# A decoder step: two batches of page keys turned ahead of the first output group, two batches of page values asked for after x is back

**Profile.** One profiled execution on the slowest core, in us unless ns is written; L12 is line 12 of the kernel. 1 busy time (PEld: TensorE's weight loads), 2 busy tenths in 40 slices (PEclk: granted clock), 3 DMA queues, 4 the chain that ended last, 5 costly groups with the idle time before them and its releaser, 6 DMA issues.

```text
span 1649.5 us, 20694 instructions
## 1 busy us (share of the span) xinstructions
PE 1502.7 (91%) x8388; PEld 650.7 (39%) x8388; DVE 619.6 (38%) x1142; ACT 284.3 (17%) x646; POOL 48.4 (3%) x62
## 2 busy tenths in 40 slices
PE   7999999898999989799999989889889889889996
PEld 3544554554444655533333333233323323323322
DVE  2056885353230532633333233233223322423325
ACT  3114335451210321200000000000010000000002
POOL 3000000001010000000000000000000000000000
PEclk9999999999999999889999999999999999999999
DMA  7311220459371278479999999999999999999994
GB/s 239 137 57 52 83 99 14 166 198 335 128 259 52 77 274 336 141 303 428 426 428 428 428 429 427 427 429 428 428 428 428 429 428 427 429 428 427 430 427 192
DMA packets 70077, 500.06 MB, mean 303 GB/s; under 512 B 6960, under 2 KB 7520, under 8 KB 45568
## 3 DMA queue, kind: packets, MB, share of 16 engines
q1 hardware_dynamic: 59136, 468.47, 69.0%
q0 software_dynamic: 7760, 23.92, 4.1%
q10 hardware_dynamic: 3120, 6.82, 1.1%
HBM read 491.97 MB, written 11.14 MB: 305 GB/s over the span
## 4 chain that ended last, share of the span: by engine, by line
PE 64%; DMA 25%; DVE 6%; ACT 4%; issue 1%; SPq 0%; ACTq 0%; DVEq 0%; POOLq 0%
PE psum L2684 17%; DMA r_h<-w 11%; PE psum L2123 10%; DMA ring<-w 9%; PE psum L2109 8%; PE psum L2699 7%; PE psum L2747 6%; PE psum L2218 3%; DMA r_mix<-w 2%; PE psum L2658 1%; PE psum L2094 1%; ACT r_c L1264 1%; DVE ring L1471 1%; PE psum L2469 1%; PE psum L2486 1%
## 5 line engine op out<-in xcount | busy, mean ns | idle before, releaser
L2684 PE MATMUL psum<-ring,r_c 128*64 128x512 f32 x1504 | 340.5, 599 | 20.2 <-DMA ring<-w 19.0
L2747 PE MATMUL psum<-ring,r_c 128*64 128x512 f32 x768 | 172.5, 597 | 32.6 <-ACT r_c L1277 21.4
L2684 PEld LDWEIGHTS psum<-ring,r_c 128*64 128x64 f32 x1504 | 104.6, 137 | 243.5 <-issue 215.2
L1988 DVE TENSOR_TENSOR r_x<-r_x,psum 128x1024 f32<-128x1024 f32 x64 | 78.0, 1221 | 264.4 <-PE psum L2699 264.3
L2109 PE MATMUL psum<-r_h,ring 128*128 128x512 f32 x320 | 140.9, 600 | 1.9 <-ACT r_h L905 1.9
L1272 ACT ACTIVATE r_c<-psum 128x512 f32<-128x512 f32 x32 | 19.1, 598 | 597.1 <-PE psum L2684 597.1
L2699 PE MATMUL psum<-r_c,early 64*128 64x512 f32 x496 | 119.4, 608 | 0.0
L2006 DVE TENSOR_SCALAR r_c<-r_c 128x512 f32<-128x512 f32 x32 | 13.5, 422 | 277.8 <-ACT r_c L1272 277.8
L2123 PE MATMUL psum<-ring,r_h 128*128 128x512 f32 x256 | 111.5, 594 | 1.1 <-DMA ring<-w_in 1.1
L2008 DVE RECIPROCAL r_c<-r_c 128x512 f32<-128x512 f32 x32 | 107.3, 3353 | 1.1
L2747 PEld LDWEIGHTS psum<-ring,r_c 128*64 128x64 f32 x768 | 52.3, 137 | 136.2 <-issue 90.3
(11 more groups left out here) (380 smaller groups left out, 1452.6 us busy)
## 6 DMA issues: line engine op xcount, KB each, us to landing
ring<-w SPq DMA_DIRECT2D x141, 2048.0 KB, 33.1
r_mix<-w SPq DMA_DIRECT2D x24, 2048.0 KB, 32.1
r_h<-w SPq DMA_DIRECT2D x24, 2048.0 KB, 31.6
ring<-w_in SPq DMA_DIRECT2D x6, 2048.0 KB, 10.2
ring<-cache_mem_v SPq DMA_DIRECT2D x8, 1024.0 KB, 10.1
ring<-cache_mem_k POOLq DMA_DIRECT2D x8, 1024.0 KB, 7.1
ring<-cache_moba_v SPq DMA_DIRECT2D x24, 256.0 KB, 6.6
ring<-w_xk SPq DMA_DIRECT2D x2, 2048.0 KB, 7.7
```

Of the source, the lines that this page charges most:

```text
L1988: return dve.tensor_tensor(x, x, psum_t[:, bank:bank + 2, :].rearrange("p a n -> p (a n)"), ALU.add)
L2684: ins = pe.matmul(psum[2 + 2 * u + m][CAP * half:CAP * (half + 1), :], xT[:, k, CAP * u:CAP * (u + 1)], (first_row(2 + m, kk) if first els ...
L2747: ins = pe.matmul(psum[7][CAP * half:CAP * (half + 1), :], heT[u][:, k % 4, CAP * (k // 4):CAP * (k // 4 + 1)], moe_place(place)[:, kk, 51 ...
```

**Timings so far.**

| what | value |
|---|---|
| time, median of 3 | 1653.86 us (1653.48 to 1657.52) |
| the profiled execution: its own time, its span | 1651.47 us, 1649.5 us |
| mean granted clock of PE | 0.987 |
| busy: PE, DVE, ACT | 1502.7 us (91%), 619.6 us (38%), 284.3 us (17%) |
| chain that ended last: PE, DMA, DVE, ACT | 64%, 25%, 6%, 4% of the span |
| DMA in the last 22 of 40 slices | mostly 427 to 430 GB/s, all tenths at 9 until the last slice |
| page keys, one DMA of 256 KB | 4.2 us to land (for two of the three key buffers) |
| page values, one DMA of 256 KB | 6.6 us to land |

**Computes.**

```python
def _layer(x, s0, moba_fn, mem_k, mem_v, ...):
    h = _rmsnorm(x, g_mix)
    proj = h @ w_in                                   # hq hf hi hg mq mk mv
    ...
    o, s_new = _hgrn2_chunked(q, kh, logf, hi, s0)    # recurrent heads; s_new is an output
    o = _rmsnorm(o, hg_norm) * silu(hg)
    att = moba_fn(mq, mk4, mv4)                       # samples: over keys and values in pages
    x = x + concatenate([o, att]) @ w_out             # called x1 in the kernel
    x = x + _cross_attn(_rmsnorm(x, g_cross), mem_k, mem_v, w_xq, w_xo)      # x2
    x = x + _hmoe(_rmsnorm(x, g_ffn), ...)            # 32 experts
...
kp = pool_k[pt].reshape(-1, MB_HEADS, MB_DIM)         # 4 pages of 128 keys for each sample
vp = pool_v[pt].reshape(-1, MB_HEADS, MB_DIM)
```

**Modification.** PE, ACT, DVE and the list of jobs turn the keys of samples 2 and 3 ahead of `rows_summed(0, 0)`, and PE computes `scores(0)` ahead of both. DVE normalises the samples' heads ahead of its first addition to x. SP asks for the keys of samples 3 and 4 ahead of the values of samples 3 and 2; for the values of samples 0 and 1 it waits until the first half of x is back, and asks after the keys of sample 5.

```diff
@@ plan_jobs
     all_of("V", "Us", range(8))
+    keys_turned("KT", 2)
+    keys_turned("KT", 3)
     add("V", "x1", 0, 0)
-    keys_turned("KT", 2)
     add("V", "x1", 0, 1)
     add("A", "hgT", NT)
-    keys_turned("KT", 3)
     add("V", "Sn", 0)
@@ SP
             key_pages(2)
+            J.wait_filled(sp, "KT", 0, 3)
+            key_pages(3)
+            J.wait_filled(sp, "KT", 1, 3)
+            key_pages(4)
             sp.wait_ge(s0_in, 16)
             value_pages(3)
             sp.wait_ge(out_memk[1], 16)
             value_pages(2)
-            J.wait_filled(sp, "KT", 0, 3)
-            key_pages(3)
-            J.wait_filled(sp, "KT", 1, 3)
-            key_pages(4)
-            J.wait_filled(sp, "hgT", NT - 1)
-            value_pages(0, 1)
             for b in (5, 6, 7):
                 J.wait_filled(sp, "KT", b - 3, 3)
                 key_pages(b)
+                if b == 5:
+                    J.wait_filled(sp, "hgT", NT - 1)
+                    sp.wait_ge(xr_in[0], 16)
+                    value_pages(0, 1)
                 if b == 6:
                     weights("o1")
@@ ACT
             keys_turned(2)
+            keys_turned(3)
             turn_heads(NT)
-            keys_turned(3)
             sample_exps(0)
@@ DVE
                 sample_states(n)
+            keys_turned(2)
+            keys_turned(3)
+            sample_heads_normed()
             dve.wait_ge(xr_in[0], 16)
             add_rows("x1", 0, 0)
-            keys_turned(2)
             add_rows("x1", 0, 1)
-            sample_heads_normed()
-            keys_turned(3)
             sample_probs(0)
@@ PE
             sample_states(range(8))
+            pe.wait_ge(qx_done, 1)
+            scores(0)
+            keys_turned(2)
+            keys_turned(3)
             J.wait_emptied(pe, "OT", NT - 1)
             J.wait_emptied(pe, "hgT", NT - 1)
             rows_summed(0, 0)
-            keys_turned(2)
-            pe.wait_ge(qx_done, 1)
-            scores(0)
             rows_summed(0, 1)
             turn_heads(NT)
-            keys_turned(3)
             scores(2)
```

**Predicted.** The prediction took PE to bound the kernel where the change acts, with one hole: 6.97 + (3.37 - 1.91) + 0.88 = 9.3 us gained, 1.5 given back, net 7.8, so 1646.2 us, between 1643.5 and 1650.5 in 8 of 10 cases.

**Effect.** Faster: a run takes 0.57% less time than it did.

| | before | after |
|---|---|---|
| time, median | 1654.8 us (1653.48 to 1657.52, 4 runs) | 1646.24 us (1645.27 to 1646.48, 4 runs) |
| ratio | | 0.9943, 95% interval 0.9924 to 0.9961 |
| profiled execution: its own time, its span | 1651.47, 1649.5 us | 1645.27, 1643.4 us |
| mean granted clock of PE | 0.987 | 0.988 |
| busy PE, DVE, ACT | 1502.7, 619.6, 284.3 us | 1503.0, 619.4, 284.0 us |

The medians differ by 8.6 us, 0.52%. The ratio, here and in the experiments, is an estimate from all executions of both kernels and not the quotient of the medians (0.9948 here); it says 0.57%. The engines are busy as long as before; a wait of PE is gone.

A forecast was written before the change was run, and what follows sets the result against it.

The forecast's parts named there:

- The hole goes: After the second output group, PE's 6.97 us wait for DVE to normalise the samples' heads was to vanish.
- a short wait of 1.5 us: Before the first output group, PE waits until DVE, updating states until 377.05 us, empties the keys' bank; 1.5 us given back.
- The other work only changes place: Beyond the net 7.8 us, all on the path, the rest of the moved work was to cost or gain nothing.
- as their banks are emptied late: Sample 3's key transposes take 3.37 us against 1.91 for sample 2 because of late-emptied banks; the change takes this away.
- x back about 6 us sooner: Without the values' 2 MB on the queues, x returns at perhaps 386 us instead of 392.4.
- the slower case: x no earlier than 392.4 us, values near 419: PE waits 13 us, time about 1659 us; slower by over 0.3%: 0.04.
- The end should move by the same amount: Behind the changed stretch, loads wait for PE events and experts' weights start when PE sets, so the net 7.8 us carries through.

**Why the prediction was right, and where it was not.**

The forecast was 1646.2 us, and 1646.24 us were measured. The main cause is the one it named: PE stood 6.97 us behind the second output group, because DVE, which had to normalise the samples' heads and to empty PSUM banks, stood in its list at the first addition to x, 21.4 us after the states' matmuls end. The change puts 5.7 us of PE's work ahead of the two output groups and lets DVE do all that PE needs before it waits for x. PE's waits between the states' matmuls and the third output group fall from 6.97 + 0.88 to 1.1 us, and that group starts 23.2 us after those matmuls instead of 31.4: 8.2 us sooner, where 7.8 were forecast. Single steps:

- The hole goes, and a short wait of 1.5 us is paid ahead for it: right in its size. The first output group was expected 7.2 us after the states' matmuls and came at 7.1. The place was another: the forecast put this wait in front of the output group, for a bank of keys that DVE had to copy out, but PE waited 0.39 + 0.32 + 0.38 us inside the transposes of sample 3's keys, for banks that DVE's updates of the states still held, and the output group behind them did not wait. Both parts of DVE's and PE's new order are needed: with the heads alone normalised first, PE still stood 4.34 us, for the bank that the first addition to x empties; with the keys turned ahead but the heads behind x, 2.52 us were left.
- "The other work only changes place": this took the keys of sample 3 as being there in time, and gave their earlier request no price. With the new order of PE, ACT and DVE but SP's requests as before, PE stood 3.98 us for these keys, and 4.4 of the 8.2 us were gained; with SP's requests alone reordered the kernel took 1655.25 us, beside 1654.17 us of before. The total was right because the change makes both together.
- The transposes behind the hole took 3.37 us instead of 1.91 "as their banks are emptied late": wrong in its cause, right in its size. The granted clock was 0.50 from 396 to 398 us. With the hole filled by transposes that compute nothing, and the banks as before, they took 1.91 us at a granted clock of 1.00. The Trainium skill, page TensorE: Matmul & The Clock Gate, Part 1, says that idleness takes PE's clock to half and activity releases it; this trace agrees, with 0.50 behind 6.97 us of idle and 1.00 where the hole was filled.
- x back about 6 us sooner without the 2 MB of values on the queues: wrong, and of no consequence. x was back after 21.3 us, as in all the kernels tried (21.3 to 21.6), and with the values of samples 0 and 1 asked for early, without the wait for x, the changed kernel took 1645.98 us. The step missed what stands in front of the read of x: a store of 1 MB of states that takes 10.3 us, so that the read starts 12.8 to 13.0 us after the states' matmuls in every kernel. While it ran, SP's queue moved 2.5 MB in 10.4 us with the values held back or not; only during the read did it move less (0.8 MB in 8.4 us instead of 1.7), and the first half of x still took 8.3 us, against 8.6. The Trainium skill, page DMA: Bandwidth & Descriptors, section Queues, rings and completion order, says that each DMA engine takes turns between the queues that have work for it; the traces agree in so far as POOL's queue moved 1.5 MB beside the 2.5 MB of SP's in those 10.4 us.
- The fear behind the slower case, values too late for their first use, didn't come true: they were asked for at 394.17 us, the first use was at 407.1 us, and PE did not wait for them.
- "The end should move by the same amount": not in the trace. A wait of 2.30 us, some 30 us behind the third output group and the same in both kernels, now leaves the clock at half speed, and 1.6 of the 8.2 us are lost there: 6.6 us are left at the cross-attention's queries. The two profiled executions differ by 6.1 us of span, since the changed one was also 1.8 us late before it came to the change and took 1.3 us less behind the queries. The medians differ by 8.6 us; with the values not held back, where the lead at the queries is 6.6 us too, they differ by 7.4 us (8 executions beside 11). Whether the end moved by 6.6 or by 8.6 us these executions don't settle.
- That 1646.2 and 1646.24 us are so close is in part luck. The forecast started from a median before of 1653.86 us, which with one more execution became 1654.8; it counted 0.4 us too little in the stretch and nothing for the 1.6 us lost behind it.

**What to carry to other kernels.**

When an engine stands at a late transfer, ask what else stands behind that place in its list: here the cost was not the addition that needed x, but the normalisation and the emptying of banks behind it, for which another engine waited. Work moved ahead of such a wait needs its inputs requested ahead as well: without the earlier request only 4.4 of 8.2 us were gained, and the request alone gained nothing. Before counting on a transfer to come sooner, look at what its start waits for. And a hole removed from a matmul engine can be followed by a lower clock at a later wait, so look at the granted clock behind every remaining wait before adding up a gain.

**What the runs showed of the hardware.**

- A wait of only 2.30 us was followed by half clock in some kernels and not in others. All eight traces have the same wait in front of the last scores of the samples. In the two with a hole of 6.9 to 7.0 us some 35 us earlier the scores took 1.92 us; in the six where that hole was shorter, filled or gone they took 2.75 to 3.55 us. What decides it, these runs don't show.
- In all eight traces the first 1 MB of states was stored on POOL's queue in 10.2 to 10.3 us and x's first half, 1 MB on the same queue, was back 21.3 to 21.6 us after the states' matmuls. With the 2 MB of values held back, SP's queue moved 0.8 to 1.0 MB in the 8.4 us of the read instead of 1.7, and POOL's queue 2.3 to 2.4 MB instead of 1.7, but only the second half of x gained by it: the two reads took 7.0 to 7.3 us on average instead of 8.6 to 8.9, and the first half was not back earlier by more than 0.3 us.
